# Causal mask on GpSimd in place of mask matmuls, value products one step later

**Profile.** How to read it: one execution, slowest core, us unless ns; L and a number is a source line. 1 busy time by engine, 2 the same in 40 slices (tenths; PEclk the granted TensorE clock), 3 DMA queues, 4 the chain that set the end, 5 groups by cost and what they waited for, 6 DMA issues and landing times.

```text
span 2825.7 us, 46615 instructions; the slowest of 8 cores (2817.5 to 2825.7 us)
## 1 busy us (share of the span) xinstructions
PE 2731.4 (97%) x17224; PEld 1344.4 (48%) x17224; DVE 913.6 (32%) x1415; ACT 1009.0 (36%) x1411; POOL 352.9 (12%) x533
## 2 busy tenths in 40 slices
PE   6999999999999999998899999989999999999998
PEld 2444444444444444445555555544444444444443
DVE  2222222222221478876332211122232322323322
ACT  1110211201111255545789999952112121121211
POOL 3000000000000244443110000120010000000000
PEclk9999999999999999999999999999999999999999
DMA  9822021020212643346432112378211202102011
GB/s 180 164 82 90 1 90 67 23 90 15 75 48 62 140 130 122 122 119 171 120 112 82 55 47 69 90 158 171 75 38 53 90 8 82 65 26 90 16 45 53
DMA packets 95179, 235.70 MB, mean 83 GB/s; under 512 B 10736, under 2 KB 46192, under 8 KB 94448
## 3 DMA queue, kind: packets, MB, share of 16 engines
q1 hardware_dynamic: 80720, 192.79, 21.2%
q0 software_dynamic: 14240, 39.93, 9.0%
HBM read 204.59 MB, written 68.03 MB: 96 GB/s over the span
## 4 chain that ended last, share of the span: by engine, by line
PE 81%; ACT 6%; issue 4%; DVE 3%; POOL 3%; DMA 2%; DVEq 0%; ACTq 0%; POOLq 0%; SPq 0%; another core or an unknown queue 0%
PE A_py L33 11%; PE C_py L33 11%; PE C_pb L33 11%; PE C_pa L33 11%; PE A_pa L33 10%; PE A_pb L33 10%; PE D_pS L33 6%; ACT D_PT L1237 6%; PE B_pP L33 4%; PE D_pO L33 3%; PE D_pY L33 3%; DMA A_W<-f1w 2%; POOL B_gr L622 1%; DVE D_xres L1288 1%; DVE B_yb L840 1%
## 5 line engine op out<-in xcount | busy, mean ns | idle before, releaser
L1237 ACT ACTIVATE D_PT<-D_pS 128x1024 bf16<-128x1024 f32 (+1 forms) x576 | 518.9, 950 | 59.2 <-PE D_pS L33 33.6
L345 ACT ACTIVATE A_sil<-A_pa 128x512 f32<-128x512 f32 x176 | 105.2, 598 | 772.5 <-PE A_pa L33 772.5
L33 PE MATMUL A_pa<-A_hT,A_W 128*128 128x512 bf16 x1408 | 336.0, 382 | 11.4 <-DMA A_W<-f1w 9.8
L33 PE MATMUL A_pb<-A_hT,A_W 128*128 128x512 bf16 x1408 | 333.3, 380 | 0.0
L33 PE MATMUL A_py<-A_W2h,A_aT 128*128 128x512 bf16 x1408 | 310.6, 379 | 0.1
L384 DVE TENSOR_TENSOR A_aT<-A_sil,A_pb 128x512 bf16<-128x512 f32 x176 | 121.1, 688 | 493.0 <-PE A_pb L33 493.0
L345 ACT ACTIVATE C_sil<-C_pa 128x512 f32<-128x512 f32 x176 | 104.9, 596 | 448.4 <-PE C_pa L33 448.4
L33 PEld LDWEIGHTS D_pO<-D_V,D_PT 128*128 128x128 bf16 x4224 | 201.6, 98 | 111.5 <-issue 5.6
L33 PE MATMUL C_py<-C_W2h,C_aTa 128*128 128x512 bf16 x1024 | 231.5, 379 | 0.0
L33 PE MATMUL C_pb<-C_hT,C_W13a 128*128 128x512 bf16 x960 | 226.8, 379 | 0.0
L33 PE MATMUL C_pa<-C_hT,C_W13a 128*128 128x512 bf16 x960 | 226.8, 379 | 0.0
(11 more groups left out here) (134 smaller groups left out, 2657.1 us busy)
## 6 DMA issues: line engine op xcount, KB each, us to landing
A_xin<-x SPq DMA_DIRECT2D x32, 512.0 KB, 8.9
A_xres<-x SPq DMA_DIRECT2D x32, 512.0 KB, 3.6
x1s<-A_xres SPq DMA_DIRECT2D x32, 512.0 KB, 2.6
B_xin<-x1s SPq DMA_DIRECT2D x32, 512.0 KB, 7.3
D_xres<-x1s SPq DMA_DIRECT2D x32, 512.0 KB, 3.8
x2s<-D_xres SPq DMA_DIRECT2D x32, 512.0 KB, 2.9
C_xin<-x2s SPq DMA_DIRECT2D x32, 512.0 KB, 6.4
C_xres<-x2s SPq DMA_DIRECT2D x32, 512.0 KB, 3.4
```

The source lines that it names most:

```text
L33: return e.matmul(out, lhsT=lhsT, rhs=rhs, start=first, stop=last)
L345: e.activation(out=self.sil[n % 2][:, :], in_=self.pa[n % 2][:, :], func=AF.Silu).then_inc(F.sil, 1)
L1237: e.activation(out=self.PT[n % 3][:, a0:a1], in_=self.pS[n % 2][:, a0:a1], func=AF.Exp).then_inc(self.s_P, 1)
```

**Old kernel.**

- time, median of 3 runs: 2833.05 us (2831.35 to 2946.6)
- time of the profiled execution: 2827.26 us
- its span on the slowest core: 2825.7 us
- TensorE busy (share of the span): 2731.4 us (97%)
- VectorE busy: 913.6 us (32%)
- ScalarE busy: 1009.0 us (36%)
- GpSimd busy: 352.9 us (12%)
- mean granted TensorE clock, slowest core: 0.994
- first to last exponential of attention (start): 1293.0 to 1874.4 us

**Reference program.**

```python
logits = jnp.einsum('bhqd,bhkd->bhqk', qi, k).astype(jnp.float32) * scale
logits = logits + Fi[..., None] - F[:, :, None, :]
qpos = i * Q_BLOCK + jnp.arange(Q_BLOCK)
allowed = key_pos[None, :] <= qpos[:, None]
logits = jnp.where(allowed, logits, -jnp.inf)
p = jax.nn.softmax(logits, axis=-1)
return jnp.einsum('bhqk,bhkd->bhqd', p.astype(v.dtype), v)
```

**Patch.** The mask matmuls and their table are gone. In a diagonal step the scores go to the exponential unmasked; afterwards one GpSimd `affine_select` sets to zero what lies above the diagonal, in both 128-column blocks of the step at once (128 partitions x 2 x 128 elements of PT). TensorE waits for this select (`s_M`) before the value products of the step. The value products come one step later in TensorE's order: after the exponential of step n it makes the scores of step n + 2 and then the value products of step n - 1. PT has a fourth buffer, and what follows a unit on VectorE, GpSimd and TensorE is also moved by a step. The hunks that drop the table `tri`, its load and its semaphore are left out here.

```diff
@@ -919,7 +917,7 @@
         def sem(name):
             return nc.alloc_semaphore("D_s_" + name)
 
-        self.PT = [at("PT%d" % i, [128, 1024], BF16, 2048 * i) for i in range(3)]
+        self.PT = [at("PT%d" % i, [128, 1024], BF16, o) for i, o in enumerate((0, 2048, 4096, 39040))]
         self.Ocp = [at("Ocp%d" % i, [128, 4, 65], F32, 6144 + 1056 * i) for i in range(4)]
         self.osq = [at("osq%d" % i, [128, 4, 65], F32, 10368 + 1056 * i) for i in range(2)]
         self.yp = [at("yp%d" % i, [128, 4, 128], BF16, 12480 + 1024 * i) for i in range(3)]
@@ -938,7 +936,7 @@
         self.s_v = [sem("v%d" % c) for c in range(NCH)]
         self.s_qc, self.s_ys = [sem("qc0"), sem("qc1")], [sem("ys0"), sem("ys1")]
         self.s_xr, self.s_st = [sem("xr%d" % i) for i in range(4)], [sem("st%d" % i) for i in range(4)]
-        self.s_S, self.s_P, self.s_PV = sem("S"), sem("P"), sem("PV")
+        self.s_S, self.s_P, self.s_PV, self.s_M = sem("S"), sem("P"), sem("PV"), sem("M")
         self.s_Ocp, self.s_osq, self.s_ss, self.s_rr, self.s_y = [sem(n) for n in ("Ocp", "osq", "ss", "rr", "y")]
         self.s_yT, self.s_yf = sem("yT"), sem("yf")
         self.s_Y, self.s_xadd = sem("Y"), sem("xadd")
@@ -956,8 +954,8 @@
         self.unit_at = {n: u for u, n in enumerate(self.end)}
 
         self.up_at = {8 * NCH - 8 + h: r for h, r in enumerate(((0, 1), (1, 2), (2, 3), (3, 5), (5, 6), (6, 7), (7, 8)))}
-        self.y_at = {self.end[u] + 2: u for u in range(8 * NCH)}
-        self.yT_at = {self.end[u] + 4: u // 2 for u in range(1, 8 * NCH, 2)}
+        self.y_at = {self.end[u] + 3: u for u in range(8 * NCH)}
+        self.yT_at = {self.end[u] + 5: u // 2 for u in range(1, 8 * NCH, 2)}
         self.w_at = {}
         for c in range(1, NCH):
             a, b = self.start_of(c) + 8, self.start_of(c + 1)
@@ -1104,10 +1102,21 @@
             e.wait_ge(self.s_y, u - 3)
         e.tensor_tensor(out=self.rr[u % 4][:, :], in0=self.ss[u % 4][:, :], in1=self.K.mhalf[:, 0:4], op=ALU.pow).then_inc(self.s_rr, 1)
 
+    def pool_mask(self, e, n):
+
+        u, parts, a0, a1 = self.steps[n]
+        o, k = parts[0][2], parts[1][2] - parts[0][2]
+        P = self.PT[n % 4][:, o:o + 2 * k].rearrange("p (b q) -> p b q", q=k)[:, :, 0:128]
+        e.wait_ge(self.s_P, n + 1)
+        e.affine_select(out=P, in_=P, pattern=[[0, 2], [1, 128]], compare_op=ALU.is_ge, fill=0.0, base=0,
+                        channel_multiplier=-1).then_inc(self.s_M, 1)
+
     def pool_body(self, e, after):
         for n in range(self.N):
-            if n in self.unit_at:
-                self.pool_root(e, self.unit_at[n])
+            if self.steps[n][1][0][0] >= 4 * (self.steps[n][0] // 8):
+                self.pool_mask(e, n)
+            if n - 2 in self.unit_at:
+                self.pool_root(e, self.unit_at[n - 2])
             if n in self.sq_at:
                 after.pool_norm(e, after.g0 + self.sq_at[n])
             if n in self.unit_at and self.unit_at[n] in self.up_at:
@@ -1116,6 +1125,7 @@
             if n == self.last_use(1):
                 e.wait_ge(self.s_PV, n + 1)
                 after.pool_up(e, 8, 15)
+        self.pool_root(e, 8 * NCH - 1)
         e.wait_ge(self.s_PV, self.N)
         after.pool_up(e, 15, NFF)
         after.pool_down(e, 0)
@@ -1136,11 +1146,8 @@
             e.wait_ge(self.s_qc[c % 2], 16 * (c // 2 + 1))
         for j, q0, o in parts:
             w = 512 - q0
-            diag = j >= 4 * c
             ins = mm(e, pS[:, o:o + w], self.keys(j // 4)[:, h, (j % 4) * 128:(j % 4 + 1) * 128], qc[0:70, h, q0:512],
-                     True, not diag)
-            if diag:
-                ins = mm(e, pS[:, o:o + 128], self.K.ident[:, :], self.K.tri[:, :], False, True)
+                     True, True)
         ins.then_inc(self.s_S, 1)
 
     def pe_values(self, e, n):
@@ -1150,11 +1157,13 @@
             e.wait_ge(self.s_Ocp, u - 1)
         if h == 0 and parts[0][0] == 4 * c:
             e.wait_ge(self.s_v[c], 16)
+        if parts[0][0] >= 4 * c:
+            e.wait_ge(self.s_M, 2 * u + 1 + parts[0][0] - 4 * c)
 
         for j, q0, o in parts:
             for t in range(q0 // 128, 4):
                 a = o + 128 * t - q0
-                ins = mm(e, self.pO[u % 2][:, t, :], self.PT[n % 3][:, a:a + 128], self.Vc[j // 4][:, j % 4, 66 * h:66 * h + 65],
+                ins = mm(e, self.pO[u % 2][:, t, :], self.PT[n % 4][:, a:a + 128], self.Vc[j // 4][:, j % 4, 66 * h:66 * h + 65],
                          j == 0 and t == 0, j == 4 * c + 2 and t == 3)
         ins.then_inc(self.s_PV, 1)
 
@@ -1197,14 +1206,14 @@
 
     def pe_body(self, e, after):
         N = self.N
-        e.wait_ge(self.K.s_tri, 16)
         self.pe_scores(e, 0)
         self.pe_scores(e, 1)
         for n in range(N):
             e.wait_ge(self.s_P, n + 1)
             if n + 2 < N:
                 self.pe_scores(e, n + 2)
-            self.pe_values(e, n)
+            if n >= 1:
+                self.pe_values(e, n - 1)
             if n in self.yT_at:
                 self.pe_turn(e, self.yT_at[n])
             for m, kc in self.w_at.get(n, ()):
@@ -1213,6 +1222,7 @@
                 if self.tp_at[n] == 0:
                     e.wait_ge(self.s_xadd, 8 * (NCH - 1))
                 after.pe_transposes(e, after.g0 + self.tp_at[n])
+        self.pe_values(e, N - 1)
         m0 = 8 * (NCH - 1)
         for m in (m0, m0 + 2):
             for kc in range(4):
@@ -1232,9 +1242,9 @@
         for n in range(self.N):
             u, parts, a0, a1 = self.steps[n]
             e.wait_ge(self.s_S, n + 1)
-            if n >= 3:
-                e.wait_ge(self.s_PV, n - 2)
-            e.activation(out=self.PT[n % 3][:, a0:a1], in_=self.pS[n % 2][:, a0:a1], func=AF.Exp).then_inc(self.s_P, 1)
+            if n >= 4:
+                e.wait_ge(self.s_PV, n - 3)
+            e.activation(out=self.PT[n % 4][:, a0:a1], in_=self.pS[n % 2][:, a0:a1], func=AF.Exp).then_inc(self.s_P, 1)
             if n in self.sq_at:
                 after.act_norm(e, after.g0 + self.sq_at[n])
 
@@ -1290,8 +1300,8 @@
     def dve_body(self, e, after):
         N = self.N
         for n in range(N):
-            if n in self.unit_at:
-                self.dve_unit(e, self.unit_at[n])
+            if n - 1 in self.unit_at:
+                self.dve_unit(e, self.unit_at[n - 1])
             for m, kc in self.w_at.get(n, ()):
                 if kc == 7:
                     self.dve_add(e, m)
@@ -1305,6 +1315,7 @@
                 if self.tp_at[n] == 0:
                     e.wait_ge(self.K.s_gfm[1], 16)
                 after.dve_evac(e, after.g0 + self.tp_at[n])
+        self.dve_unit(e, 8 * NCH - 1)
         self.dve_scale(e, 8 * NCH - 1)
         self.dve_turned(e, 4 * NCH - 1)
         for m in range(8 * (NCH - 1), 8 * NCH):
```

More of the change, by code:

```diff
@@ L47, in __init__ @@
         self.ident = at("ident", [128, 128], BF16, 0)
-        self.tri = at("tri", [128, 128], BF16, 256)
         self.lsc = at("lsc", [128, 65], F32, 512)
@@ L52, in __init__ @@
         self.gfm = [at("gfmA", [128, 8], F32, 1056), at("gfmC", [128, 8], F32, 1088)]
-        self.s_ident, self.s_tri, self.s_mh = [nc.alloc_semaphore("G_s_" + n) for n in ("ident", "tri", "mh")]
-        self.s_lsc = nc.alloc_semaphore("G_s_lsc")
+        self.s_ident, self.s_mh, self.s_lsc = [nc.alloc_semaphore("G_s_" + n) for n in ("ident", "mh", "lsc")]
         self.s_gfm = [nc.alloc_semaphore("G_s_gfm%d" % i) for i in range(2)]
@@ L1328, in build_nc @@
                     ("lng", [128, 512]), ("lnb", [128, 512]), ("ws", [128, 8, 128]), ("bsT", [128, 8]), ("og", [128, 8]),
-                    ("wo", [128, 8, D]), ("nmask", [128, 128]), ("smask", [128, 128])):
+                    ("wo", [128, 8, D]), ("smask", [128, 128])):
         dr[nm] = din(nm, shp)
@@ L1371, in pool_prog @@
         A.pool_down(e, 1)
-        e.dma_start(out=K.tri[:, :], in_=dr["nmask"]).then_inc(K.s_tri, 16)
         e.memset(K.lsc[:, 0:64], 1.0).then_inc(K.s_lsc, 1)
@@ L1457, in make_inmaps @@
         "og": fm(g("mix_out_g")[0], 8), "wo": wl(g("w_out")[0], 8),
-        "nmask": -30000.0 * (pi[:, None] > pi[None, :]).astype(np.float32),
         "smask": ((pi[None, :] // 64) >= (pi[:, None] // 64)).astype(np.float32),
```

**Forecast.** ScalarE was taken to bound attention, TensorE close behind, with gains limited to ScalarE's 59.2 us idle before exponentials. Mask matmuls -12, first chunk +4, second +2, end +1 gave -5 us: 2833 to 2828 us, range 2810 to 2847 us.

**After the run.** The edit hardly moved the run time (+0.32%).

| | before | after |
|---|---|---|
| time, median of 10 runs | 2833.2 us | 2840.95 us |
| ratio, 95% interval | | 1.0032 (1.002 to 1.0043) |
| span of the profiled execution, slowest core | 2825.7 us | 2839.8 us |
| granted TensorE clock, lowest and highest core | 0.994, 0.997 | 0.986, 0.990 |

A forecast was written before the change was run, and what follows sets the result against it.

The forecast's parts named there:

- on the path: Diagonal steps of attention: exponentials wait for TensorE, so 12 of the 15 us of removed mask matmuls shorten the time.
- slack for the select: From the third chunk on, one step of slack covers each GpSimd select, estimated at 0.5 us.
- its loop with the root: First chunk: value products, VectorE, root and two selects take 2.1 us a unit against 1.55, costing 4 us; second chunk perhaps 2.
- The strongest way to the slower side: Attention: a select takes over 1 us, all 64 units wait about 0.5 us for it, and the time is 2850 us.

**Why the prediction was wrong.**

The forecast was 5 us faster, from 2833 to 2828 us; measured was 0.32% slower, about 9 us. Two things had no term in the sum. The main cause is TensorE's clock, which the forecast took as given: in the first 60 us of attention TensorE ran 26.9 us at 0.50 of its clock (mean of the cores) against 6.0 us before, and the first two chunks took 62.0 instead of 56.9 us. With mask matmuls instead of selects in these two chunks alone, 2.6 us at 0.50 were left, the chunks took 56.1 us, and the ratio of the kernel's time to before fell from 1.0032 (1.002 to 1.0043) to 1.0019 (1.0010 to 1.0028). Second, the value products and the work behind a unit moved by one step (the later step below) while the output matmuls stayed, and ran into each other: TensorE's wait for VectorE's addition before an output matmul grew from 11.7 to 15.7 us. With the output matmuls moved by a step as well, the ratio fell further to 1.0004 (0.9992 to 1.0016). The two edits together take the loss away; how it divides between them is known only roughly, since each of these intervals overlaps the next.

Point by point:

- Taking 256 mask matmuls off TensorE at 0.06 us each was to bring 15 us, 12 of them on the path. The price of one was right: in the trace before, the next matmul starts 0.06 us after one (1302.19 to 1302.25 us). The Trainium skill, page "TensorE: Matmul & The Clock Gate", section "Wait — 56ns, not 53.3ns?", gives 55.6 ns from start to start for 128 columns at full clock, and this 0.06 us agrees. The share on the path was too high. In the chunks 4 to 6, of two kernels with the later step and without selects, the one with mask matmuls took 277.1 us and the one without 274.9 us: 2.2 us for 96 matmuls that cost 96 x 0.06 = 5.8 us, so 40% and not 80%. ScalarE's exponentials fill those chunks (95 of 100 us busy from 1490 us on, before and after), and they did not get shorter.
- The later step was counted as slack for the select and given no cost. With mask matmuls kept and no select in the program, the later step, with its fourth buffer, made the kernel 0.39% slower (0.13 to 0.64%; 0.33% by the medians, since one run of 2862.09 us raises the mean). On VectorE the three operations that close a unit come a step later in its order, while the additions that an output matmul waits for stayed where they were. Moving the output matmuls and their additions by one step brought TensorE's wait from 15.3 back to 11.2 us and the ratio from 1.0039 to 1.0021. In the chunks 4 to 6 the later step costs 2.5 us (277.1 against 274.6) that this did not bring back, and in the changed kernel, which took 274.9 us there, it eats up what the missing mask matmuls gave. TensorE's wait before it turns results is longer with the later step alone (6.5 us against 4.7 us before); whether this is the 2.5 us was not tried.
- The select was estimated at 0.5 us and took 0.417 us. That one step of slack would cover it from the third chunk on held. In the first two chunks its loop with the root was to cost 6 us. Without selects and mask matmuls they took 60.4 us, with selects 62.0 us, at the same half clock: 1.6 us, a quarter of the forecast.
- The clock was taken as given. Its price is read from one program on eight cores: with mask matmuls and the later step, cores that kept the full clock took 56.1 to 56.6 us for the first two chunks, and a core with 17.1 us at 0.50 took 61.6 us. Without any mask, where nothing waits for GpSimd and TensorE has less to do, they took 60.4 us. At 0.3 us for each us at 0.50 (5.5 us for 17.1), the 20.9 us more at 0.50 come to 6 us, against a loss of 5.1 us in these chunks. Later in attention the time at 0.50 rose too, by 3.8 us in the chunks 2 and 3 and by 9.8 us from chunk 7 on (means of the cores). At 0.5 and 0.4 us for each, again read from cores of one kernel that differ in it, that is an estimated 2 and 4 us. Together the clock comes to some 12 us, about as much as attention grew in the profiled executions (12.5 us, mean of the cores). So by this estimate the cost of the later step and of the selects and the gain of the missing mask matmuls about cancel. Only the first two chunks' part was tried by an edit.
- The strongest way to the slower side was a select of over 1 us, with 64 units waiting for it. That is not what happened: on the slowest core of the changed kernel TensorE waited for a select once, for 1.37 us.

What brings the clock down stays open. It falls without mask matmuls and without selects, and it falls with both; only the kernels with mask matmuls and no select in the first two chunks stayed near the level of before (2.6 to 9.4 us at 0.50 in the first 60 us, 6.0 us before). Issuing each score matmul of the first chunk twice did not keep it up (28.2 us at 0.50, ratio 1.0040). On the slowest core of the changed kernel the clock fell at 1298.2 us, and the pair of score matmuls at 1298.25 us was already slow (0.69 us); the one long stop for a select came after it and ended at 1300.31 us, so that stop did not begin it. From the start of attention until the fall TensorE had worked in short bursts and stood idle for 0.85 us at most. Open too is the end of attention, from chunk 7 on, where the changed kernel has 16.2 us at 0.50 against 6.4 us before (mean of the cores) and takes 149.2 against 146.4 us (median); the extra time goes with the clock, as said, but no run isolated why it falls there.

**What to carry to other kernels.**

When work moves by a step in one engine's order, list what was placed around it by hand (here output matmuls and the additions that free their bank) and move it along, or price the collisions; in the chunks 4 to 6 they, and whatever else the later step brought, cost as much (2.5 us) as the work that was saved (2.2 us). In a stretch with short steps, look at the granted clock stretch by stretch, since a kernel that does less on TensorE can be slower there: without any mask the first two chunks took 60.4 us, with the mask matmuls 57.6 us. Time saved on an engine counts only where the chain of waits runs through it: in the long chunks, where ScalarE was busy for 95 of 100 us, 40% of it came through.

**What the runs showed of the hardware.**

- A GpSimd select over 128 partitions x 256 bf16 elements in place takes 0.400 to 0.590 us, 0.417 us on average.
- At the lower clock a pair of score matmuls of 512 and 128 columns took 0.72 us against 0.43 us, but attention paid only 0.3 us for each us at half clock in the first two chunks (5.5 us for 17.1 us, cores of one execution), against 0.5 us in the chunks 2 and 3 (3.2 us for 6.8 us).
- TensorE's records can fill a stretch and leave it slow: 19.57 of 20 us busy and the granted clock at 0.50, where each score matmul of the first chunk was issued twice.
